# Router scores with the weights standing, copied and turned back by the tensor engine

**Profiler page.** How to read it: one execution, slowest core, us unless ns; L and a number is a source line. 1 busy time by engine, 2 the same in 40 slices (tenths; PEclk the granted TensorE clock), 3 DMA queues, 4 the chain that set the end, 5 groups by cost and what they waited for, 6 DMA issues and landing times. The chain is left out here.

```text
span 2189.9 us, 43441 instructions
## 1 busy us (share of the span) xinstructions
PE 2008.1 (92%) x16048; PEld 1753.0 (80%) x16048; DVE 1468.9 (67%) x2769; ACT 1111.4 (51%) x1983; POOL 290.1 (13%) x419
## 2 busy tenths in 40 slices
PE   7999998899897899798899379999999999999996
PEld 6877876777786777676788279999999999999995
DVE  5466575666666577676348857777777777778876
ACT  5322322456565523265322156767666667667774
POOL 1101101000000011100122001111111111111234
PEclk9999998999998999999999689999999999999998
DMA  5211100100002122211233088787778787778995
GB/s 180 83 31 31 35 26 16 38 20 24 19 6 82 48 59 83 64 53 53 106 114 114 36 273 260 249 258 249 259 247 262 245 260 248 255 255 301 348 323 188
DMA packets 183465, 317.82 MB, mean 145 GB/s; under 512 B 11872, under 2 KB 82016, under 8 KB 183328
## 3 DMA queue, kind: packets, MB, share of 16 engines
q1 hardware_dynamic: 169984, 281.06, 38.1%
q0 software_dynamic: 8608, 30.68, 5.6%
q10 hardware_dynamic: 4736, 4.19, 0.6%
HBM read 279.97 MB, written 35.91 MB: 144 GB/s over the span
## 5 line engine op out<-in xcount | busy, mean ns | idle before, releaser
L2267 DVE TENSOR_TENSOR we_lo<-raw,we_hi 128x1024 fp32r<-128x1024 f32 x384 | 466.1, 1224 | 188.8 <-ACT we_hi L2192 187.8
L2158 PE MATMUL psum<-x_parts,we_hi 128*128 128x384 f32 x2048 | 585.0, 360 | 3.1 <-DVE we_lo L2267 3.1
L2160 PE MATMUL psum<-x_parts,we_lo 128*128 128x192 f32 x2048 | 513.4, 251 | 0.0
L2192 ACT CAST we_hi<-raw 128x1024 fp32r<-128x1024 f32 x384 | 400.1, 1054 | 156.6 <-PE psum L2160 93.3
L2160 PEld LDWEIGHTS psum<-x_parts,we_lo 128*128 128x128 f32 x2048 | 392.0, 191 | 0.6
L2158 PEld LDWEIGHTS psum<-x_parts,we_hi 128*128 128x128 f32 x2048 | 385.5, 188 | 4.1 <-issue 3.5
L599 PE MATMUL psum<-hT_hi,w_hi 128*128 128x512 f32 x512 | 215.5, 421 | 0.8 <-issue 0.8
L601 PE MATMUL psum<-hT_hi,w_lo 128*128 128x512 f32 x512 | 203.6, 398 | 0.0
L600 PE MATMUL psum<-hT_lo,w_hi 128*128 128x512 f32 x512 | 202.9, 396 | 0.0
L599 PE MATMUL psum<-hP_hi,w_hi 128*128 128x512 f32 x256 | 109.5, 428 | 15.9 <-DVE w_lo L572 11.6
L601 PEld LDWEIGHTS psum<-hT_hi,w_lo 128*128 128x128 f32 x512 | 97.8, 191 | 22.0
(11 more groups left out here) (313 smaller groups left out, 3774.0 us busy)
## 6 DMA issues: line engine op xcount, KB each, us to landing
raw<-in_w_gate SPq DMA_DIRECT2D x128, 512.0 KB, 4.7
raw<-in_w_up SPq DMA_DIRECT2D x128, 512.0 KB, 6.7
raw<-in_w_down SPq DMA_DIRECT2D x128, 512.0 KB, 5.0
w_raw<-in_w_in SPq DMA_DIRECT2D x96, 256.0 KB, 2.9
y_rows<-x SPq DMA_DIRECT2D x12, 512.0 KB, 2.6
h_rows<-h SPq DMA_DIRECT2D x12, 512.0 KB, 2.9
y<-y_rows SPq DMA_DIRECT2D x12, 512.0 KB, 7.9
w_raw_s<-in_w_in SPq DMA_DIRECT2D x16, 256.0 KB, 2.9
```

The source lines that it names most:

```text
L2158: pe.matmul(out[:, 0:2 * SLOTS], w_hi[:, s, at], x_parts[p][:, k, :, :], start=(k == 0), stop=False, skip_group_check=True)
L2160: mm = pe.matmul(out[:, SLOTS:2 * SLOTS], w_lo[:, s, at], x_hi[p][:, k, :], start=False, stop=(k == DT - 1), skip_group_check=True)
L2192: act.copy(w_hi[:, n % PARTS, :], raw[:, s, :]).then_inc(hi.sem, 1)
L2267: dve.tensor_tensor(w_lo[:, n % PARTS, :], raw[:, n % RAW, :], w_hi[:, n % PARTS, :].bitcast(F32), ALU.subtract).then_inc(lo.sem, 1)
```

**Timings so far.**

| quantity | value |
|---|---|
| time, median of 3 runs | 2191.64 us (2188.64 to 2191.95) |
| profiled execution: time / span | 2191.68 us / 2189.9 us |
| PE busy over the span | 2008.1 us (92%) |
| DVE busy over the span | 1468.9 us (67%) |
| ACT busy over the span | 1111.4 us (51%) |
| PE / DVE busy, 1160 to 1200 us | 40.00 / 34.37 us of 40 |
| PE / DVE busy, 1200 to 1228 us | 22.47 / 24.50 us of 28 |
| PE / DVE busy, 1228 to 1260 us | 1.24 / 23.54 us of 32 |
| mean granted clock of the span | 0.968 |

**Task.**

```python
x = x + mixer(h, ...)                        # ends with ... @ w_out
h = rms_norm(x, norm_ffn_g)
# expert_choice_ffn:
aff = jax.nn.softmax((flat @ w_router).astype(jnp.float32), axis=-1)   # 16 experts
g, idx = lax.top_k(aff.T, cap)               # cap 128 and 64 rows per expert
xs = flat[idx]
...
```

**Modification.** The router's weights become the standing operand and the 128 turned rows the moving one, so the scores come out as 16 x 128 (`FLAT`). ScalarE copies them to SBUF (`flat`), and TensorE turns them back to 128 x 16 (`logits`). The first part of the next tile's sum is put between the scores and the turning back, and in the common order four `choose` steps now stand ahead of the step that has the row maximum.

```diff
-        {..., "g_row_o": ([P, D], F32), "merging": ([P, 6, P], F32)}))
+        {..., "g_row_o": ([P, D], F32), "merging": ([P, 6, P], F32), "flat": ([EXPERTS, P], F32)}))
...
@@ -1610,6 +1611,7 @@
     added, squared, mean, powed, normed = (plain(s) for s in ("added", "squared", "mean", "powed", "normed"))
     y_out, h_out = [plain(f"y_out{s}") for s in range(2)], [plain(f"h_out{s}") for s in range(2)]
     turned, h_turned, logits = plain("turned"), plain("h_turned"), plain("logits")
+    scored, flattened = plain("scored"), plain("flattened")
     highest, exped, inverse, shared, shares_turned, placed = (plain(s) for s in ("highest", "exped", "inverse", "shared", "shares_turned", "placed"))
     chosen = Rounds(plain("chosen"), aff, aff_last, shares, index)
     xr, x1, h2 = mem.xr, mem.x1, mem.h2
@@ -1618,6 +1620,7 @@
     e_row, a_row = small[:, 6, :], small[:, 7, :]
     chunked = lambda bank: bank[:].rearrange("p (n c) -> p n c", c=P)
     SUMS, TURNS, LOGITS, TURNED = (banks[6:8], banks[0:2]), banks[2:4], banks[4], banks[5]
+    FLAT = LOGITS[0:EXPERTS, P:2 * P]
     x_of = lambda t: xs[0][t * P:(t + 1) * P, :] if t < T_SAMPLE // P else xs[1][t * P - T_SAMPLE:(t + 1) * P - T_SAMPLE, :]
 
     def mixed_half(u):
@@ -1661,8 +1664,10 @@
         some = lambda n: itertools.islice(choices, n)
         if t + 1 < NT:
             tiles.append(("split", 2 * t + 2))
+        if t == 0:
+            tiles.append(("sum", t, 0))
         if t < NT:
-            tiles += [("sum", t, 0), ("sum", t, 1)]
+            tiles.append(("sum", t, 1))
         if t >= 2:
             tiles.append(("place", t - 2))
         if t:
@@ -1674,7 +1679,12 @@
         if t < NT:
             tiles += [("square", t), *some(2), ("mean", t), *some(1), ("norm", t)]
         if t:
-            tiles += [("top", t - 1), *some(1), ("route", t - 1)]
+            tiles.append(("top", t - 1))
+        tiles += some(4)
+        if t + 1 < NT:
+            tiles.append(("sum", t + 1, 0))
+        if t:
+            tiles += [("logits", t - 1), *some(1), ("route", t - 1)]
         tiles += choices
     tiles = [step for step in tiles if not any(step in steps for steps in beside.values())]
     tiles.append(("place", NT - 1))
@@ -1756,13 +1766,17 @@
                     pe.wait_ge(r_in, 16)
                 pe.wait_ge(h_turned, 2 * (t + 1))
                 if t:
-                    pe.wait_ge(exped, t)
+                    pe.wait_ge(flattened, t)
                 else:
                     pe.wait_ge(before.signals["mixed"].sem, before.signals["mixed"].last(HEADS - 1))
                 for n in range(DT):
-                    mm = pe.matmul(LOGITS[:, 0:EXPERTS], mem.h2T[:, n, :], mem.router[:, n, :], start=(n == 0),
-                                   stop=(n == DT - 1))
-                mm.then_inc(logits, 1)
+                    mm = pe.matmul(FLAT, mem.router[:, n, :], mem.h2T[:, n, :], start=(n == 0), stop=(n == DT - 1))
+                mm.then_inc(scored, 1)
+            elif kind == "logits":
+                pe.wait_ge(flattened, t + 1)
+                if t:
+                    pe.wait_ge(exped, t)
+                pe.transpose(LOGITS[:, 0:EXPERTS], mem.flat[:], ident[0:EXPERTS, 0:EXPERTS]).then_inc(logits, 1)
             elif kind == "place":
                 pe.wait_ge(shared, t + 1)
                 if t:
@@ -1807,7 +1821,7 @@
                 for b in range(2):
                     act.wait_ge(turned, 2 * t + b + 1)
                     if t:
-                        act.wait_ge(logits, t)
+                        act.wait_ge(scored, t)
                     act.copy(mem.h2T[:, 4 * b:4 * b + 4, :], chunked(TURNS[b])).then_inc(h_turned, 1)
             elif kind == "square":
                 act.wait_ge(added, 2 * t + 2)
@@ -1816,6 +1830,11 @@
                 else:
                     act.wait_ge(before.signals["mixed"].sem, before.signals["mixed"].last(HEADS - 1))
                 act.activation(mem.junk[:], x1[t % 2][:], ACT.Square, accum_out=ss[:, t:t + 1]).then_inc(squared, 1)
+            elif kind == "top":
+                act.wait_ge(scored, t + 1)
+                if t:
+                    act.wait_ge(logits, t)
+                act.copy(mem.flat[:], FLAT).then_inc(flattened, 1)
             elif kind == "route":
                 act.wait_ge(highest, t + 1)
                 if t:
@@ -1880,7 +1899,7 @@
                     dve.wait_ge(g_in, 16)
                 dve.scalar_tensor_tensor(h2[t % 2][:], x1[t % 2][:], rstd[:, t:t + 1], mem.g_row[:], ALU.mult,
                                          ALU.mult).then_inc(normed, 1)
-            elif kind == "top":
+            elif kind == "logits":
                 dve.wait_ge(logits, t + 1)
                 dve.tensor_reduce(top[:, t:t + 1], LOGITS[:, 0:EXPERTS], AX_X, ALU.max, negate=True).then_inc(highest, 1)
             elif kind == "route":
```

More of the change, by code:

```diff
@@ L353, in mixer_memory @@
          **{f"{name}{n}_p": ([P, TP], F32R) for name in ("q_hi", "q_lo", "k_both") for n in range(2)}, "wo_raw": ([P, D], F32)},
-        {"x1_0": ([P, D], F32), "xr_0": ([P, D], F32), "x1_1": ([P, D], F32), "xr_1": ([P, D], F32), "g_row_o": ([P, D], F32), "merging": ([P, 6, P], F32)}))
+        {"x1_0": ([P, D], F32), "xr_0": ([P, D], F32), "x1_1": ([P, D], F32), "xr_1": ([P, D], F32), "g_row_o": ([P, D], F32), "merging": ([P, 6, P], F32), "flat": ([EXPERTS, P], F32)}))
     s.land = [land[:, n, :] for n in range(3)] + [of_h["land3"], of_h["land4"]]
@@ L369, in mixer_memory @@
     o.raw = [land[:, n, :] for n in range(2)] + [of_p_late["wo_raw"]]
+    o.flat = of_o["flat"]
     o.x1, o.xr, o.g_row, o.merging = [of_o["x1_0"], of_o["x1_1"]], [of_o["xr_0"], of_o["xr_1"]], of_o["g_row_o"], of_o["merging"]
```

**Predicted.** TensorE was taken to set the pace, with VectorE's order deciding: 1 us of TensorE's own cost + 12 us of stalls in six tiles + 4 us in the last = 17 us, so 2208 us, range 2199 to 2216.

**Effect.** Change in run time: +0.85%.

| quantity | before | after |
|---|---|---|
| time, median of 4 runs each | 2191.12 us (2188.64 to 2191.95) | 2210.49 us (2210.28 to 2210.93) |
| ratio, 95% interval | | 1.0085 [1.0073, 1.0097] |
| span of the profiled execution | 2189.9 us | 2208.5 us |
| PE / DVE busy, 1120 to 1160 us | 40.00 / 25.24 us | 38.27 / 24.39 us |
| PE / DVE busy, 1160 to 1200 us | 40.00 / 34.37 us | 38.29 / 29.32 us |

The kernel became slower by 19.4 us. In the changed kernel the lines have moved: L1750 to L1752 are the sums, L1762 the turn, L1773 the scores, L1779 the turning back, L1784 the transpose of the shares (`place`), L1888 the residual add, L1904 the row maximum, L1911 the shares, L1867 GpSimd's subtraction for the low part (`split`).

What follows compares the result with a forecast made beforehand.

Steps and rivals of the forecast that it cites:

- TensorE would stall at the transpose of the shares: Four top-k steps before the row maximum take 3.05 us, about 3.2 with a wait; TensorE stalls for what exceeds its slack.
- about a microsecond to spare: VectorE, with twelve top-k steps per tile in tiles 5 to 11, was said to have this slack in each.
- 1.8 us in each of four tiles: TensorE's stall at the transpose of the shares: about 3.2 us of lateness less 1.36 us of slack, in four tiles.
- 2.5 us in each of two tiles: TensorE's stall at the transpose of the shares: 3.2 us of lateness less 0.65 us of slack, in two tiles.
- 4 us in the last tile: Transpose already waited for, so the whole 3.2 us count; the copy and turn back add about 1.
- about +1 us over the tiles without top-k steps: TensorE's own cost: router block even, turning back one more transpose of some 0.1 to 0.3 us per tile.
- TensorE's own cost counts only in tiles without top-k steps: The forecast counted TensorE's own extra work, about +1 us, over the tiles without top-k steps.
- The forecast way to the other side: Router matmuls issue twice as fast, 0.85 us per tile over 12 tiles, no waits: about 2182 us; chance of faster 0.05.

**Why the prediction was right, and where its terms missed.**

The main cause of the 19.4 us is the order on VectorE. Four top-k steps were put ahead of the row maximum, so the shares came about 3 us later in each tile with such steps, and TensorE stood still at their transpose. The kernel before with this one move, its router untouched, took 2209.69 us against 2190.97 (ratio 1.0090 [1.0073, 1.0107]), nearly all of the change's effect; with the move undone and the rest of the change kept, the kernel took 2198.94 us.

- **That TensorE would stall at the transpose of the shares: right.** The forecast counted 3.05 us for four top-k steps and took off the slack that the transpose had, 1.36 us in earlier tiles and 0.65 us in later ones. In tile 9 the maximum now starts 8.18 us behind the residual add (1192.99 to 1201.17) where it was 5.03 us (1187.76 to 1192.79): 3.15 us later. That the stall is what costs, and not the lateness, was shown by moving only the transpose of the shares, and ScalarE's copy of it, behind the next turn and two more parts of the sum: 2197.77 us, with VectorE as late as in the changed kernel. The forecast's "about a microsecond to spare" on VectorE holds for the later of these tiles alone: before the change it stood idle for 2.1 us ahead of the residual adds of tiles 6 to 9 and 1.14 us ahead of those of 10 and 11. No term rests on it.
- **1.8 us in each of four tiles: right in size.** The steps of tiles 5 to 8 grew from 13.75 to 15.44 us, by 1.69. But the bracket on the transpose shows only 0.86 us. The new form had already made TensorE later by 0.65 us in each tile, and this filled part of the hole; with the old form the same step of 15.44 us shows a wait of 1.51 us. So the path over VectorE sets the length of these steps, in either form.
- **2.5 us in each of two tiles: mis-sized in one.** Tile 10 grew by 2.59 us, tile 9 by 5.26. In tile 9 the shares took 1.31 us instead of 0.23, because they ran while GpSimd subtracted; the wait became 2.84 us, and TensorE's granted clock was 0.57 in the 4 us that followed. With GpSimd made to start after the shares, they took 0.23 us, the clock behind the wait was 1.00, and the step was 16.33 us. These 2.7 us are about what separates the forecast, 2208, from 2210.49.
- **4 us in the last tile: right.** It grew by 3.78 us. With the four steps moved alone it grew by 3.16 us, where the forecast counted 3.2, and with the rest of the change alone by 0.62, where it counted about 1.
- **TensorE's own costs, "about +1 us over the tiles without top-k steps": mis-sized.** The router block was taken as even and the turning back as 0.1 to 0.3 us. Measured are 0.24 and 0.36 us, and 0.65 per tile in all: 1.95 us in tiles 2 to 4. Against that, the step of tile 1 became 1.22 us shorter, which the forecast did not have. What is left, 0.7 us, is near the forecast's 1 by luck.
- **That TensorE's own cost counts only in tiles without top-k steps: right.** The rest of the change without the four steps' move costs 8.0 us, the move with the old form 18.7, and both together 19.4, not 26.7. In tiles 5 to 10, where TensorE waits, its own extra work of 0.65 us a tile is hidden in the wait, 3.9 us in all. Another 2.6 us are the tiles 9 and 10 of the move with the old form, 20.01 and 17.96 us against 19.01 and 16.34 with both; there the granted clock was down at both waits, 0.50 and 0.74.

The forecast way to the other side, router matmuls at twice the rate through short weight loads, did not come (half of the block's 1.85 us is 0.93, and not the 0.85 us per tile that the forecast took): a load of 16 columns took 97 ns in the median and one of 128 columns 192, but the 16 matmuls still started about 0.11 us apart, now with 128 columns moving.

The Trainium skill, page "SBUF — State Buffer", section "Who interferes with whom", says that VectorE in a mode with two ports shares a port pair with GpSimd, that one of the two then blocks in full, and that a `tensor_scalar` can be such an instruction. The trace fits this: the shares' `tensor_scalar` took 1.31 us beside GpSimd's 1.26, ended within 0.03 us of it, and was back at 0.23 when the two no longer met. Which mode it ran in, no run here shows.

The Trainium skill, page "TensorEngine Tiling (Array Packing)", section "Key Properties", says that changing the tiling mode drains TensorE. The trace fits this, with an idle gap of 0.35 us ahead of the weight loads of the block with 16 columns and again ahead of the turning back with 16 rows; in which mode either ran, no run here shows.

**What to carry to other kernels.**

When work is moved ahead of a small result on one engine, look up who stands still for that result, and how much slack it has there: 3 us of lateness cost 1.7 us per tile here where TensorE's next instruction needed the result, and nothing where the next turn and two parts of the sum stood in between. Losses on two engines need not add up: here the path over VectorE set the step, and TensorE's own 0.65 us vanished in the wait. Where a result comes later than before, look also at what it now runs beside and at the clock behind the longer wait; together they made one tile twice as costly as its neighbour.

**What was not expected of the hardware.**

- **A small VectorE instruction held up by GpSimd.** A `tensor_scalar` of 128x16 took 1.31 us beside a subtraction on GpSimd of 1.26 us, in place of 0.23. The record of VectorE starts 0.02 us before that of GpSimd, and VectorE was still the one held up. In tiles 5 to 8 the subtraction started some 0.17 us behind the shares' start and its record overlaps only their last 0.06 us; there they took 0.23 us.
- **The clock behind a wait.** Behind waits of TensorE of up to 1.76 us in these tiles the granted clock stayed at 1.00; behind one of 2.84 us it was 0.57 over 4 us. In the kernel before with only the four steps moved it was 0.50 in the 4 us around the end of a wait of 3.49 us, and down before that end, and 0.74 in the stretch of 3.5 us around the end of one of 2.41. That the shorter wait kept it up was seen in one tile, where the wait was cut from 2.84 to 1.76 us.
- **The first tile.** Its router block begins at half clock in both kernels. From the block's start the granted clock was 0.50 over the first 4 us and 0.66 to 0.70 over the next 4 in the two profiles with the old form, 16 columns moving; in the four with the new one, 128 columns moving, it was 0.64 to 0.65 and then 1.00. The step of tile 1 was 19.92 and 20.05 us with the old form and 18.61 to 18.78 with the new one. What of the new form did it was not tried.
